# Eighteen branch units: the input's two parts side by side in 512-column products, in two PSUM banks each

**Profile.** One profiled execution on the slowest core, in us unless ns is written; L12 is line 12 of the kernel. 1 busy time (PEld: TensorE's weight loads), 2 busy tenths in 40 slices (PEclk: granted clock), 3 DMA queues, 4 the chain that ended last, 5 costly groups with the idle time before them and its releaser, 6 DMA issues.

```text
span 1198.8 us, 24765 instructions
## 1 busy us (share of the span) xinstructions
PE 1161.2 (97%) x9416; PEld 1074.1 (90%) x9416; DVE 901.7 (75%) x1305; ACT 662.6 (55%) x974; POOL 362.9 (30%) x326
## 2 busy tenths in 40 slices
PE   8999999899999999999999999999999989999998
PEld 8988678889999999989888999998898789999987
DVE  6989674456678888866757898887676768888853
ACT  5686943454445555544557565554455656555631
POOL 6634101000013555312102245550155023555400
PEclk9999999999999999999999999999999999999999
DMA  8644211236556555555432555555554325555551
GB/s 302 217 149 136 88 36 39 72 125 193 181 187 200 178 182 179 177 192 176 159 124 88 191 173 180 176 176 188 183 173 141 124 71 176 176 175 175 180 189 71
DMA packets 53987, 188.77 MB, mean 157 GB/s; under 512 B 6032, under 2 KB 6160, under 8 KB 53520
## 3 DMA queue, kind: packets, MB, share of 16 engines
q1 hardware_dynamic: 52304, 182.47, 46.9%
q10 hardware_dynamic: 1600, 5.12, 1.3%
HBM read 186.52 MB, written 1.05 MB: 156 GB/s over the span
## 4 chain that ended last, share of the span: by engine, by line
PE 78%; DVE 10%; ACT 7%; issue 3%; DMA 1%; POOL 0%; SPq 0%; DVEq 0%; ACTq 0%; POOLq 0%
PE psA L483 70%; PE psB L483 8%; ACT arena L1253 3%; DVE rounded L1878 3%; DVE arena L1881 3%; ACT rounded L1253 2%; DVE arena L1878 2%; ACT L1253 2%; DMA arena<-in_x 1%; DVE arena L2234 0%; DVE rounded L1881 0%; DVE arena L2389 0%; DVE arena L2330 0%; DVE arena L1912 0%; DVE arena L2283 0%
## 5 line engine op out<-in xcount | busy, mean ns | idle before, releaser
L483 PE MATMUL psA<-rounded,rounded 128*128 128x256 f32 (+1 forms) x7440 | 1011.6, 297 | 16.6 <-DVE rounded L1878 14.7
L483 PEld LDWEIGHTS psA<-rounded,rounded 128*128 128x128 f32 x7440 | 954.1, 191 | 67.3 <-issue 13.4
L1878 DVE TENSOR_TENSOR rounded<-arena,rounded 128x1024 fp32r<-128x1024 f32 (+2 forms) x362 | 458.4, 1287 | 71.6 <-ACT rounded L1253 67.8
L1253 ACT ACTIVATE rounded<-arena 128x1024 fp32r<-128x1024 f32 (+2 forms) x444 | 389.3, 922 | 184.3 <-PE psA L483 62.6
L1708 POOL TENSOR_TENSOR arena<-arena 128x256 f32<-128x256 f32 (+1 forms) x121 | 161.4, 1340 | 589.5 <-ACT arena L1253 220.9
L1253 ACT ACTIVATE arena<-arena 128x256 f32<-128x256 f32 (+6 forms) x276 | 145.4, 562 | 187.3 <-DVE arena L1878 135.1
L1881 DVE SCALAR_TENSOR_TENSOR arena<-arena 128x255 f32<-128x255 f32 (+4 forms) x338 | 177.5, 569 | 31.5 <-ACT arena L1253 21.3
L483 PE MATMUL psB<-arena 64*64 64x64 f32 (+9 forms) x1464 | 136.3, 285 | 10.1 <-DVE arena L1878 3.8
L483 PEld LDWEIGHTS psB<-arena 64*64 64x64 f32 (+4 forms) x1464 | 93.8, 152 | 41.8 <-issue 27.0
L1878 DVE TENSOR_TENSOR arena<-arena,psA 128x256 f32<-128x256 f32 (+1 forms) x84 | 38.4, 458 | 68.6 <-PE psA L483 43.4
L1795 POOL TENSOR_TENSOR rounded<-arena,rounded 128x256 f32 (+1 forms) x63 | 86.0, 1365 | 10.0 <-POOL rounded L1793 8.8
(11 more groups left out here) (73 smaller groups left out, 190.9 us busy)
## 6 DMA issues: line engine op xcount, KB each, us to landing
arena<-in_w SPq DMA_DIRECT2D x343, 512.0 KB, 3.5
arena<-in_mem ACTq DMA_DIRECT2D x2, 512.0 KB, 6.4
arena<-in_x ACTq DMA_DIRECT2D x1, 1024.0 KB, 4.9
arena<-in_con ACTq DMA_DIRECT2D x1, 1024.0 KB, 5.9
out<-arena SPq DMA_DIRECT2D x1, 1024.0 KB, 3.9
arena<-in_con ACTq DMA_DIRECT2D x1, 992.0 KB, 5.1
arena<-in_w SPq DMA_DIRECT2D x2, 256.0 KB, 3.2
arena<-in_x SPq DMA_DIRECT2D x2, 256.0 KB, 5.5
```

What stands on the lines that cost most here:

```text
L483: ins_ = nc.tensor.matmul(o, l, r, start=start, stop=stop, skip_group_check=shared)
L1253: return nc.scalar.activation(o, i, f, **kw)
L1878: return V.tensor_tensor(o, a, b, op)
```

**Starting point.**

| | before |
|---|---|
| time, median of 3 runs (lowest, highest) | 1202.19 us (1202.01, 1202.54) |
| the profiled execution's own time | 1200.83 us |
| its span in the trace | 1198.8 us |
| PE (TensorE matmul) busy | 1161.2 us, 97% |
| PEld (TensorE weight load) busy | 1074.1 us, 90% |
| DVE (VectorE) busy | 901.7 us, 75% |
| ACT (ScalarE) busy | 662.6 us, 55% |
| granted TensorE clock, mean | 0.999 |

**Computes.**

```python
h = rms_norm(x, norm1_g)
proj = h @ w_in                       # its last 3 * 1024 columns are gate_logits
ys = jnp.stack([y_a, y_b, y_m], axis=2)                      # (b, t, 3, 512)
branch_out = jnp.einsum('btnc,ncd->btnd', ys, w_branch)      # (b, t, 3, 1024)
gates = jax.nn.sigmoid(gate_logits.reshape(b, t, 3, 1024))
merged = jnp.sum(gates * branch_out, axis=2)
x = x + merged @ w_out
x = x + conv_ffn(x, norm2_g, w_up, conv_w, conv_b, w_down)
# three more blocks follow
```

**Change tried.** Units 6 to 23 take two entries of the list of banks each: `gbr{m}.{n}` for the gate's logits (eight blocks) and `br{m}.{n}` for the branch's product (four blocks). A block is now two matmuls in place of three: the weight's upper part with the input's upper and rest parts side by side (512 columns), and the weight's rest with the input's upper part (256 columns). So a bank ends with two halves that have to be added. ScalarE copies the first half to SBUF and VectorE adds the second from PSUM, once for the logits, ahead of the sigmoid, and once for the product. VectorE's product with the gate then reads SBUF. The order of weight blocks in memory stays; the points up to which each engine has prepared weight slots are now computed per `gbr` and per `br`.

```diff
@@ list of units
+USUM = 6
-       ... + [f"br{m}.{n}" for m, n in BR]
+       ... + [g + f"br{m}.{n}" for u, (m, n) in enumerate(BR) for g in (("",) if u < USUM else ("g", ""))]
...
-        blocks += 12 if n.startswith("br") else KF if n.startswith("down") else 2 * KD
+        blocks += KD if n.startswith("gbr") else W4 if "g" + n in LIN else 12 if n.startswith("br") else KF if n.startswith("down") else 2 * KD
...
+        gsum = view(z1 + 43.5, 2, T)
+        half = view(z1, 2, T)
@@ TensorE, branch(u)
+                if u >= USUM:
+                    o = open_("g" + name)
+                    for k in range(KD):
+                        last = mm_sum(o, weights(1), H, k, k == 0, k == KD - 1)
+                    close(last, "g" + name)
+                    o = open_(name)
+                    for k in range(W4):
+                        w = weights(1)
+                        if u == 2 * KD and k in (0, 2):
+                            ready(pe, "ys_split", 3 + k // 2)
+                        last = mm_sum(o, w, (YH, ys), n * W4 + k, k == 0, k == W4 - 1)
+                    close(last, name)
+                    return
@@ ScalarE, gate_of(u)
+                if u >= USUM:
+                    split_to(SLOT_END[name] + 2)
+                    act.wait_ge(*full("g" + name))
+                    A(gsum[:, u % 2, :], bank("g" + name)[:, 0:T], ACT.Copy).then_inc(sem("half"), 1)
+                    act.wait_ge(*freed("g" + name))
+                    A(sgm[:, u % 2, :], gsum[:, u % 2, :], ACT.Sigmoid).then_inc(sem("gate"), 1)
+                    act.wait_ge(*full(name))
+                    A(half[:, u % 2, :], bank(name)[:, 0:T], ACT.Copy).then_inc(sem("half"), 1)
+                    return
@@ VectorE, merge(u)
+                g = sgm[:, u % 2, :]
+                if u >= USUM:
+                    o = take("g" + name)
+                    ready(dve, "half", 2 * (u - USUM) + 1)
+                    release(tt(gsum[:, u % 2, :], gsum[:, u % 2, :], o[:, T:2 * T], ALU.add), "g" + name)
+                    o = take(name)
+                    ready(dve, "half", 2 * (u - USUM) + 2)
+                    release(tt(prod, half[:, u % 2, :], o[:, T:2 * T], ALU.add), name)
+                    dve.wait_ge(*freed(name))
+                    ready(dve, "gate", u + 1)
+                    if n == ORDER[0]:
+                        step(tt(mg[:, m, :], prod, g, ALU.mult))
+                        return
+                    step(tt(prod, prod, g, ALU.mult))
+                    if n:
+                        step(tt(mg[:, m, :], mg[:, m, :], prod, ALU.add))
+                    else:
+                        tt(mg[:, m, :], mg[:, m, :], prod, ALU.add).then_inc(sem("merged"), 1)
+                        ready(dve, "merged", m + 1)
+                    return
```

More of the change, by code:

```diff
@@ L127 @@
 assert ORDER[2] == 0
+USUM = 6
 LIN = ([f"rw{u}" for u in range(7)] + ["sq0", "sq1", "sk0", "sk1", "sv0", "sv1", "mq0", "mq1",
-       "mk0", "mk1", "mv0", "mv1"] + [f"br{m}.{n}" for m, n in BR]
+       "mk0", "mk1", "mv0", "mv1"] + [g + f"br{m}.{n}" for u, (m, n) in enumerate(BR) for g in (("",) if u < USUM else ("g", ""))]
        + [f"wo{u}" for u in range(4)] + ffn_units(0)
@@ L845, in branch @@
                         continue
[L846 to L849, removed]
+                    if k == KD and u in (0, 1):
+                        ready(pe, "ys_split", u + 1)
                     last = mm3(o[:, T:2 * T], weights(1), part((YH, ys), slice(0, P), n * W4 + k - KD),
@@ L2112, in merge @@
                 name = f"br{m}.{n}"
+                g = sgm[:, u % 2, :]
[18 more added lines that the diff above has]
+                    return
                 o = take(name)
                 ready(dve, "gate", u + 1)
-                g = sgm[:, u % 2, :]
                 if n == ORDER[0]:
```

**Estimate beforehand.** TensorE was taken to bound units 8 to 23. A gain of 1.4 us, less 0.7 for the pauses and 0.1 for extra closings, gave 0.6 us faster: 1201.6 us, range 1200.4 to 1203.4.

**Outcome.** Run time stayed within half a per cent, down by 0.21%.

| | before | after |
|---|---|---|
| time, median of 14 runs (lowest, highest) | 1202.05 us (1198.58, 1203.62) | 1199.11 us (1197.69, 1200.73) |
| ratio after to before, 95% interval | | 0.9979 (0.9972 to 0.9986) |
| span of the profiled execution | 1198.8 us | 1197.2 us |
| granted TensorE clock, mean | 0.999 | 0.999 |

The kernel became 2.9 us faster, 0.21%; by the interval 1.7 to 3.4 us. The forecast was 0.6 us with a lower bound of 1200.4 us, so the result lies outside.

What follows compares the result with a forecast made beforehand.

Steps and rivals of the forecast that it cites:

- the price of a block: Branch units: a two-matmul block takes 0.353 us against 0.360, a unit 4.24 us; eighteen units save about 1.4 us.
- the pauses at the start: Start of the stretch: TensorE's second wait for weight slots grows by 0.5 to 0.9 us, about half of the gain.
- VectorE later in the stretch: Later in the stretch VectorE needs about 4.0 of 4.24 us a unit: nearly full, but it keeps up.
- the strongest way to a slower end: Last units: VectorE needs over 4.5 us, TensorE waits some 3 us, ending near 1204.8 us; slower by over 0.2%: 0.10.
- the extra closings: Units with two banks each: the additional bank closings lose 0.1 us in all.

**Why the prediction was wrong.**

The forecast was 1201.6 us, 0.6 us faster, with nothing under 1200.4 us expected. Measured were 1199.11 us against 1202.05 us, 2.9 us faster.

**Main cause.** The eighteen branch units close sooner, because each of their blocks has one matmul fewer at the same streamed columns. A unit took 4.32 us before and 4.16 us after. With the same two banks, copies and additions, but three matmuls of 256 columns to a block, a unit took 4.32 us and the kernel 1202.34 us against 1202.13 us, ratio 1.0002 (0.9993 to 1.0011): the gain was gone. So one matmul and weight load fewer per block is what made the kernel faster, and it paid nearly twice what was put down for it, 2.6 us in place of 1.4.

**What failed: the price of a block.** The forecast took it from the down projections' units (22 blocks each, in the same two-matmul form), 0.353 us against 0.360 us, and so a unit of 4.24 us and 1.4 us for all eighteen. The measured block was 0.347 us from 276.9 us on. Up to there it was 0.353 us. The two-matmul block ran in one of two rhythms, 353.3 or 346.7 ns, and kept it till something irregular happened to TensorE. The 216 blocks save 6.7 ns each in the slow rhythm, 1.4 us as forecast; the 177 blocks or so that lie in the fast one (61.3 us at 0.347 us) save another 6.7 ns, 1.2 us, which could not be read off the down units, since all of them ran in the slow one. That the rhythm outlasts its start, and isn't made by the work that the other engines do meanwhile, was shown twice. Without the copies and additions all later units took 4.24 us; with narrow additional matmuls put in, the same kernel had units of 4.16 us between them. And in the untouched down units such matmuls brought 7.77 us down to 7.63 us. In the changed kernel the fast rhythm began at a hold of 0.09 us in unit 9 (a step that took 325 ns in place of 232), a wait for a weight slot whose split VectorE, with its added work, ended at 276.80 us. In two further kernels with the same branch units, which differ in the down projections alone, it was there right after the second pause, and the stretch took as long to within 0.02 us, so 4.16 us was no accident of one execution. That the rhythm came to the help of the change is luck all the same: nothing in it was built for that. The medians agree that it paid (1199.73 us without the additions, whose trace has the slow rhythm throughout, 1199.11 us with them). What in the timing of an irregular step decides is open: a narrow matmul of 64 columns started the fast rhythm and one of 48 did not in one place, and 24 columns did in another.

**What was smaller than forecast: the pauses at the start.** TensorE stands twice for weight slots at the start of the stretch of units 6 to 23. VectorE's addition for the logits now stands ahead of the split that TensorE waits for; the second pause was forecast to grow by 0.5 to 0.9 us. It grew from 0.21 to 0.59 us, and the first from 1.32 to 1.42 us: 0.48 us together, where the sum had 0.7; the second pause alone lies below its range. The direction was right, and so was its cause: without the additions the second pause was 0.26 us. With the sum 1.4 + 1.2 - 0.48 - 0.09 = 2.0 us (the last term is the hold), the stretch from unit 6 to unit 23 is accounted for: it went from 80.4 to 78.4 us.

**What held, but with less room than put down: VectorE later in the stretch.** VectorE's unit was put at about 4.0 of 4.24 us and thought to keep up. TensorE indeed didn't pause again in the stretch but for that hold. Yet with a wait of 0.83 us for ScalarE's copy in every second unit VectorE took 4.20 us a unit in the last ones, against TensorE's 4.16: it fell back by 0.04 us a unit, and the slots that it had split ahead covered that. Order counts here as much as busy time. With one slot's split put ahead of the logits' addition, no operation added, that wait came in every unit, VectorE took 4.66 us a unit, TensorE waited for splits (0.73, 0.55 and 0.61 us near the end of the stretch and behind it), and the kernel took 1204.38 us. That is the strongest way to a slower end that the forecast named: waits between VectorE's operations, over 4.5 us a unit in the last units, some 1204.8 us. The changed kernel stayed clear of it by the order of two operations.

**What fell: a cost of the extra closings.** 0.1 us was put down for it. In the kernel with three matmuls to a block and two banks a unit took 4.32 us, as with one bank: a closing cost nothing that the trace shows. Two banks a unit do run out sooner: with the slot's split put ahead of the addition TensorE stood 0.50 us for a bank that the addition had yet to free.

**What was not in the sum.** The parts behind the stretch took 0.4 us less, in the kernel with three matmuls to a block as well. The trace of the kernel before has a wait of 0.16 us for a weight slot there that none of the changed ones has; the rest was not traced. Whether it is an effect of the change is open: from TensorE's first matmul into the banks of psB behind the stretch to the end it is 830.8 us before and 830.4 to 830.5 us in three of the changed kernels, but 831.0 us with the split put ahead of the addition and 830.9 us without additions but with the narrow matmuls in the branch units, both the same as the changed kernel behind the stretch. The traces' 2.0 + 0.4 = 2.4 us lies inside the measured 1.7 to 3.4 us; the 0.5 us to the medians' 2.9 stand in no trace. From the forecast's 0.6 us to the stretch's 2.0 the fast rhythm accounts for 1.2, the smaller pauses for 0.2 and the free closings for 0.1, less 0.1 for the hold.

The Trainium skill, "TensorE: Matmul & The Clock Gate", section "Back-to-back issue gap", gives an isolated gap of columns / 2.4 + 2.5 ns. An estimate by it is 327.5 ns for three matmuls of 256 columns and 325.0 ns for one of 512 and one of 256, a saving of 2.5 ns a block. The measured 360 ns and 353 or 347 ns are dearer and further apart, and the measurement decides. The same section says that loads and matmuls together set the spacing in a real kernel; every matmul here has a weight load of its own (9200 of each) and the blocks take longer than the isolated gaps add up to, which agrees, but no run here separates the loads' share.

**What to carry to other kernels.**

Where TensorE is the bound, putting two moving operands of 256 columns with the same weights into one matmul of 512 was worth 6.7 to 13.3 ns of a block's 360 per saved matmul here, and it stayed a gain while the halves' additions kept pace with TensorE. A price taken from another stage carries that stage's rhythm with it: look at the single starts, and give the price a range. On engines that work in program order, an operation that another engine waits for should come before a split that is needed later; one line the other way round cost 5 us. And busy time alone doesn't tell an engine's room: count the waits in its unit too.

**What the runs showed of the hardware.**

At a mean granted clock of 0.997 to 1.0 (the 2.4 GHz level), a repeated pair of weight load and matmul with 512 and with 256 columns had two lasting rhythms, 350-350-360 ns (mean 353.3) and 350-343 ns (mean 346.7; in some places 347 throughout). TensorE stayed in one for up to 170 to 190 blocks on end, and each of the two was seen both with and without VectorE's and ScalarE's added work. A hold of 0.09 us or one narrow matmul could change it, and did so in some places and not in others. Three loads with matmuls of 256 columns took 360 ns in every such unit that was looked at, 120 ns each.
